# mLSTM projections in three rounded products: second query group, values and keys, by spans of 384 tokens

**Trace summary.** How to read it: one execution, slowest core, us unless ns; L and a number is a source line. 1 busy time by engine, 2 the same in 40 slices (tenths; PEclk the granted TensorE clock), 3 DMA queues, 4 the chain that set the end, 5 groups by cost and what they waited for, 6 DMA issues and landing times. The chain is left out here.

```text
span 2143.0 us, 31045 instructions
## 1 busy us (share of the span) xinstructions
PE 1948.6 (91%) x8581; PEld 1320.2 (62%) x8582; DVE 1225.0 (57%) x1818; ACT 1027.3 (48%) x1478; POOL 746.7 (35%) x764
## 2 busy tenths in 40 slices
PE   4787998999998899599999999999999999999980
PEld 2344444558898455366776776767777777666760
DVE  2376445200678579785566566556656656555556
ACT  3354542100224211265666666666666666665652
POOL 4211000000004114444656544346656663335340
PEclk8899999999999899699999999999999999999995
DMA  8742100110103322535975998975688788987854
GB/s 258 236 140 99 58 20 20 49 39 17 15 1 122 110 89 89 196 127 199 290 274 137 318 339 255 305 213 150 193 258 249 240 269 286 301 284 254 284 141 179
DMA packets 108984, 380.62 MB, mean 178 GB/s; under 512 B 28413, under 2 KB 42749, under 8 KB 83965
## 3 DMA queue, kind: packets, MB, share of 16 engines
q1 hardware_dynamic: 62508, 261.05, 32.9%
q0 software_dynamic: 46128, 118.81, 21.8%
q10 hardware_dynamic: 290, 0.02, 0.0%
HBM read 336.59 MB, written 81.45 MB: 195 GB/s over the span
## 5 line engine op out<-in xcount | busy, mean ns | idle before, releaser
L1961 DVE TENSOR_TENSOR wupl<-big,wuph 128x2048 fp32r<-128x2048 f32 x234 | 525.9, 2289 | 453.4 <-ACT wuph L1899 449.3
L1899 ACT ACTIVATE wuph<-big 128x2048 fp32r (+1 forms) x234 | 435.9, 1916 | 8.5 <-SPq L1639 5.0
L1824 PE MATMUL bank<-w,hT 128*128 (+1 forms) x920 | 414.1, 593 | 0.5 <-issue 0.5
L1803 PE MATMUL bank<-wuph,xTh 128*128 128x512 f32 x928 | 371.7, 401 | 6.5 <-DVE xTl L1970 6.3
L1803 PE MATMUL bank<-wuph,xTl 128*128 128x512 f32 x928 | 364.5, 393 | 0.0
L1803 PE MATMUL bank<-wupl,xTh 128*128 128x512 f32 x928 | 363.3, 392 | 0.0
L1737 POOL DMA_INDIRECT yacc_scratch<-y,idx_s x106 | 208.8, 1969 | 411.7 <-issue 369.7
L1824 PEld LDWEIGHTS bank<-w,hT 128*128 128x128 f32 x920 | 166.0, 190 | 166.0 <-issue 165.9
L1889 ACT ACTIVATE y<-bank 128x512 f32<-128x512 f32 x115 | 68.8, 598 | 286.0 <-PE bank L1824 246.0
L1803 PEld LDWEIGHTS bank<-wuph,xTh 128*128 128x128 f32 x928 | 175.7, 189 | 42.1 <-issue 8.5
L1803 PEld LDWEIGHTS bank<-wuph,xTl 128*128 128x128 f32 x928 | 174.4, 188 | 37.0
(11 more groups left out here) (347 smaller groups left out, 2494.0 us busy)
## 6 DMA issues: line engine op xcount, KB each, us to landing
big<-in_exp_w SPq DMA_DIRECT2D x128, 1024.0 KB, 9.1
w<-in_exp_w SPq DMA_DIRECT2D x64, 1024.0 KB, 8.7
wada<-in_w_ada POOLq DMA_DIRECT2D x16, 1024.0 KB, 6.5
wada<-in_w_ada SPq DMA_DIRECT2D x4, 2048.0 KB, 12.2
wg<-in_w_in SPq DMA_DIRECT2D x8, 1024.0 KB, 5.6
x<-x_scratch SPq DMA_DIRECT2D x9, 512.0 KB, 4.1
x_scratch<-x SPq DMA_DIRECT2D x9, 512.0 KB, 3.6
hn_scratch<-hn SPq DMA_DIRECT2D x9, 512.0 KB, 2.9
```

The lines of the kernel that those rows point to most:

```text
L1803: mm = pe.matmul(b_up[j][:, :], x[:, k, :], w[:, :, k, :], start=(k == 0 and i == 0), stop=(k == KT - 1 and i == 2))
L1824: mm = pe.matmul(b_down[half][:, :], hT[:, i, :], w2[:, at, i, half * 512:(half + 1) * 512].rearrange("p s n -> p (s n)"), start=(i == 0), ...
L1899: act.activation(part13(wup[j][0], half), raw13(e % WSLOT, half), ACT.Copy).then_inc(w_high, 1)
L1961: dve.tensor_tensor(part13(wup[j][1], half), raw13(e % WSLOT, half), part13(wup[j][0], half).bitcast(F32), ALU.subtract).then_inc(w_low, 1)
```

**Timings so far.**

- time, median of 3 runs: 2145.06 us (2141.28 to 2153.23)
- profiled execution, own time: 2144.8 us
- profiled execution, span: 2143.0 us
- mean granted TensorE clock: 0.963
- TensorE matmul busy: 1948.6 us (91%)
- VectorE busy: 1225.0 us (57%)
- ScalarE busy: 1027.3 us (48%)

**Task.**

```python
hn = rmsnorm(x, lp['norm1']) * (1 + sc1) + sh1          # 1152 x 1024
z = (hn @ lp['w_in']).astype(jnp.float32)
q, k, v, o, gt, xr, gr = jnp.split(z, cuts, axis=-1)    # q, k, v, o: 512 columns each
q, k, v = heads(q), heads(k) * (ML_HEAD ** -0.5), heads(v)
```

**Patch.** The first query group stays as it is. The second query group, the two value groups and the two key groups (15 parts: five groups, each for three spans of 384 tokens) are computed as three fp32r products. ScalarE writes the high part of each weight group (`part_high`) and of each of the 8 slices of the input span (`high`); VectorE writes the low parts (`part_rest`, `rest`), those of the weights in place of the loaded weights. Each weight group is loaded three times, once for each span. The parts lie at fixed offsets in memory of other tiles that isn't in use at that time: the states' tile `S`, the block-diagonal weights, the first part of `yT` and three rows of `hbuf`. So the states are loaded after the last-but-one part, the input's high slices wait for the gelu, and the gelu is reordered (the affine step moves from VectorE to ScalarE).

```diff
+        SPAN = 3 * P
+        NSPAN = N // SPAN
+        PARTS = [QC + 256, VC, VC + 256, KC, KC + 256]
+        NP, NG = len(PARTS), len(PARTS) * NSPAN
+        loads = [QC] + PARTS * NSPAN + [OC, OC + 256]
...
+        w_hi = [at(f"w_hi{j}", [P, KT, 256], offset)[:, :, :] for j, offset in enumerate((m.at_big + 4 * KT * N, at_S))]
+        w_lo = [at(f"w_lo{j}", [P, KT, 256], offset)[:, :, :] for j, offset in enumerate(m.at_wg)]
+        x_hi = at("x_hi", [P, KT, SPAN], m.at_yT)
+        x_lo = [at(f"x_lo{j}", [P, 3, SPAN], m.at_hbuf + 4 * N * row) for j, row in enumerate((3, 1, 0))]
...
@@ SyncE
+            sp.wait_ge(w_used, NG)
+            for d in range(2):
+                sp.dma_start(S[:, 1, d, :, 0:P], a["state_mlstm_C"][0, 0, d].rearrange("h d e -> d h e")).then_inc(s_state, 16)
...
@@ TensorE
+            def features(i):
+
+                s, first_part, last_part = i // NP, i % NP == 0, i % NP == NP - 1
+                wh, wl = w_hi[i % 2], w_low(i)
+                for c in range(2):
+                    bank = ring.fill()
+                    cs = slice(c * P, (c + 1) * P)
                     for k in range(KT):
+                        if first_part and c == 0:
+                            pe.wait_ge(x_low, KT * s + k + 1)
+                        for n, (w, x) in enumerate(((wh, span_high(k)), (wh, span_low(k)), (wl, span_high(k)))):
+                            mm = pe.matmul(bank[:, 0:SPAN], w[:, k, cs], x, start=(k == 0 and n == 0), stop=(k == KT - 1 and n == 2))
+                        if last_part and c == 1 and k < KT - 1:
+                            mm.then_inc(x_used, 1)
+                    ring.filled(mm)
+
+            def tokens(i):
+
+                wh, wl = w_hi[i % 2], w_low(i)
+                for t in range(3):
+                    bank = ring.fill()
+                    ts = slice(t * P, (t + 1) * P)
+                    for k in range(KT):
+                        for n, (x, w) in enumerate(((span_high(k), wh), (span_high(k), wl), (span_low(k), wh))):
+                            mm = pe.matmul(bank[:, 0:256], x[:, ts], w[:, k, :], start=(k == 0 and n == 0), stop=(k == KT - 1 and n == 2))
+                    ring.filled(mm)
+
+            for i in range(NG):
+                pe.wait_ge(g_low, i + 1)
+                (tokens if i % NP in (1, 2) else features)(i)
+                used()
...
@@ ScalarE
+            def part_high(i):
+                landed(act, 1 + i)
+                if i >= 2:
+                    act.wait_ge(w_used, i)
+                act.activation(w_hi[i % 2], buf(1 + i)[:, :, :], ACT.Copy).then_inc(g_high, 1)
+
+            def high(s, k):
+                if s == 0:
+                    act.wait_ge(gelu_out, k // 3 + 1)
+                elif k < KT - 1:
+                    act.wait_ge(x_used, (KT - 1) * (s - 1) + k + 1)
+                else:
+                    act.wait_ge(w_used, NP * s + 1)
+                act.activation(span_high(k), span_raw(s, k), ACT.Copy).then_inc(x_high, 1)
...
+            for i in range(NG):
+                if i + 1 < NG:
+                    part_high(i + 1)
+                part_out(i, 0)
+                s = i // NP + 1
+                if i % NP == NP - 1 and s < NSPAN:
+                    for k in range(KT - 1):
+                        high(s, k)
+                    part_out(i, 1)
+                    high(s, KT - 1)
+                else:
+                    part_out(i, 1)
+                if i % NP in (1, 2):
+                    part_out(i, 2)
...
@@ VectorE
+            def part_rest(i):
+                dve.wait_ge(g_high, i + 1)
+                dve.tensor_tensor(w_low(i), buf(1 + i)[:, :, :], w_hi[i % 2].bitcast(F32), ALU.subtract).then_inc(g_low, 1)
+
+            def rest(s, k):
+                if s == 0 and k // 3 == 1:
+                    dve.wait_ge(gelu_out, RT - 1)
+                dve.wait_ge(x_high, KT * s + k + 1)
+                dve.tensor_tensor(span_low(k), span_raw(s, k), span_high(k).bitcast(F32), ALU.subtract).then_inc(x_low, 1)
```

More of the change, by code:

```diff
@@ L88, in shape_constants, with next_address @@
     return c, row, col
+def next_address(nc):
+    return -(-nc.sbuf_base // 32) * 32
 class Steps:
@@ L899, in stage_mlstm @@
         v = sb("v", [P, NT, H, P + 1])
+        at_S = next_address(nc)
         S = sb("S", [P, 2, 2, H, P + 1])
@@ L917, in stage_mlstm, with span_high, span_low, span_raw @@
         w_in = a["w_in"][0].rearrange("(k p) n -> p k n", p=P)
-        groups = [QC, QC + 256, KC, KC + 256, VC, VC + 256, OC, OC + 256]
+        SPAN = 3 * P
[3 more added lines that the diff above has]
+        loads = [QC] + PARTS * NSPAN + [OC, OC + 256]
+        O_AT = 1 + NG
+        at = lambda name, shape, offset: nc.alloc_sbuf_tensor_at(name, shape, F32R, offset=offset)
+        w_hi = [at(f"w_hi{j}", [P, KT, 256], offset)[:, :, :] for j, offset in enumerate((m.at_big + 4 * KT * N, at_S))]
+        w_lo = [at(f"w_lo{j}", [P, KT, 256], offset)[:, :, :] for j, offset in enumerate(m.at_wg)]
+        x_hi = at("x_hi", [P, KT, SPAN], m.at_yT)
+        x_lo = [at(f"x_lo{j}", [P, 3, SPAN], m.at_hbuf + 4 * N * row) for j, row in enumerate((3, 1, 0))]
+        g_high, g_low, x_high, x_low, x_used = (sem(n) for n in ("part_high", "part_low", "span_high", "span_low", "span_used"))
+        def span_high(k):
+            return x_hi[:, k, :]
+        def span_low(k):
+            return x_lo[k // 3][:, k % 3, :]
+        def span_raw(s, k):
+            return m.hnT[:, k, s * SPAN:(s + 1) * SPAN]
+        def w_low(i):
+            return w_lo[(RG_GROUPS + 1 + i) % NW]
         order = [(0, 0), (1, 0)]
@@ L937, in out_gate @@
             return m.yT[:, 0:H, c * P:(c + 1) * P]
-        first = 3 * 2 * H + NT
+        first = 2 * len(SPANS) + NSPAN * (3 * 2 + 2 * 3)
         def buf(g):
@@ L957, in _ @@
         def _(sp):
-            for g, c0 in enumerate(groups):
+            for g, c0 in enumerate(loads):
                 if g < 2:
@@ L963, in _ @@
                 sp.dma_start(buf(g)[:, :, :], w_in[:, :, c0:c0 + 256]).then_inc(s_w[(RG_GROUPS + g) % NW], 16)
[L964 to L968, removed]
+            sp.wait_ge(w_used, NG)
+            for d in range(2):
+                sp.dma_start(S[:, 1, d, :, 0:P], a["state_mlstm_C"][0, 0, d].rearrange("h d e -> d h e")).then_inc(s_state, 16)
+                sp.dma_start(S[:, 1, d, :, P:P + 1], a["state_mlstm_n"][0, 0, d].rearrange("h (d o) -> d h o", o=1),
+                             allow_slow_non_contiguous=True).then_inc(s_state, 16)
             sp.wait_ge(unit_done, 2)
@@ L986, in _ @@
             pool.memset(v[:, :, :, P:P + 1], 1.0).then_inc(pset, 1)
+            pool.wait_ge(w_used, NG)
             pool.memset(S[:, 0, :, :, :], 0.0).then_inc(pset, 1)
@@ L1005, in used @@
                 pe.sem_inc(w_used, 1)
[L1007 to L1010, removed]
+            landed(pe, 0)
+            for c in range(2):
                 for t0, nt in SPANS:
@@ L1013, in _ @@
                     for k in range(KT):
-                        mm = pe.matmul(bank[:, 0:nt], buf(g)[:, k, (mt % 2) * P:(mt % 2 + 1) * P], m.hnT[:, k, t0:t0 + nt],
+                        mm = pe.matmul(bank[:, 0:nt], buf(0)[:, k, c * P:(c + 1) * P], m.hnT[:, k, t0:t0 + nt],
                                        start=(k == 0), stop=(k == KT - 1))
                     ring.filled(mm)
[L1017 to L1023, removed]
-                    for k in range(KT):
-                        mm = pe.matmul(bank[:, j * 256:(j + 1) * 256], m.hnT[:, k, t * P:(t + 1) * P],
-                                       buf(g + j)[:, k, :], start=(k == 0), stop=(k == KT - 1))
-                ring.filled(mm)
+            used()
@@ L1032, in half_gate @@
                 if i in (0, 2):
-                    landed(pe, 6 + j)
+                    landed(pe, O_AT + j)
                 bank = ring.fill()
                 for k in range(KT):
-                    mm = pe.matmul(bank[:, 0:256], m.hnT[:, k, c * P:(c + 1) * P], buf(6 + j)[:, k, :],
+                    mm = pe.matmul(bank[:, 0:256], m.hnT[:, k, c * P:(c + 1) * P], buf(O_AT + j)[:, k, :],
                                    start=(k == 0), stop=(k == KT - 1))
                 ring.filled(mm)
[L1040 to L1045, removed]
             for n in range(-1, U + 3):
@@ L1104, in square, with affine @@
                 act.activation(m.gt[i % 2], m.yT[:, i, :], ACT.Square).then_inc(gelu_sq, 1)
+            def affine(i):
+                act.wait_ge(gelu_sq, (1, 2, 5, 7)[i])
+                act.activation(m.gt[i % 2], m.gt[i % 2], ACT.Identity, scale=0.044715, bias=m.ones[:, 0:1]).then_inc(gelu_sq, 1)
             def tanh(i):
@@ L1108, in tanh, with head_rows, part_out @@
                 act.activation(m.gt[i % 2], m.gt[i % 2], ACT.Tanh, scale=0.7978845608028654).then_inc(gelu_a, 1)
+            def head_rows(dst, scale, h, t0, nt):
+                bank = ring.drain()
```

(76 more changed lines are left out.)

**After the run.** Faster: a run takes 0.99% less time than it did.

The changed kernel takes 2125.98 us (median of six runs, 2124.05 to 2127.84) against 2143.17 us before (median of six, 2140.87 to 2153.23). The ratio is 0.9901 with a 95% interval of 0.9882 to 0.9919, which is 21 us less (17 to 25 us). The difference of the medians is 17.2 us; the kernel before scatters over 12 us, so the interval is the better figure.

A forecast was written before the change was run, and what follows sets the result against it. TensorE was taken as the limit: feature and value parts 76 + 53 = 129 us, plus 5, 3 and 4 us, make 141 us in place of 158 us, 17 us less; predicted 2128 us, range 2117 to 2141 us.

The forecast's parts named there:

- TensorE as the limit: Before the change, one 256-column group over all tokens: TensorE busy 31.69 of 32 us, so 158 us of its time at stake.
- The splitting: Rounding a weight part, 1.9 us on ScalarE and 2.3 us on VectorE, stays hidden against 8.4 us for a part.
- The rate of the rounded products: In the 15 parts: columns at 2.4 GHz plus 15 ns, 0.175 us for 384 columns and 0.122 us for 256.
- Weight loads in every product, the strongest way to a slower kernel: Each rounded product pays its own 188 ns load: 864 loads take 162 us, kernel near 2161 us; slower by over 0.5% 0.08.
- The ends of parts: TensorE waits for its last product at each of 15 part ends: 5 us added.
- The span changes and the start: 3 us for two span changes, new x parts following slice by slice; 4 us for gelu freeing memory and late state load.

**Why the prediction was right.**

The prediction was 2128 us (2117 to 2141), from 17 us less time on TensorE; the time is 2125.98 us, and the ratio of 0.9901 (0.9882 to 0.9919) is 21 us less.

**The main cause: three rounded products take less TensorE time than one fp32 matmul.** The second query group, the values and the keys took 157.6 us and now take 134.5 us, at full granted clock before and after. With the structure of the changed kernel and fp32 matmuls in place of the rounded products, they took 163.35 us, and the kernel was no faster than before (ratio 1.0012, 0.9994 to 1.0031). So the arithmetic gives 28.8 us, and the structure that it needs takes back 5.7 us.

**TensorE as the limit: right.** It is busy 129.92 of the 134.50 us. The splitting was to stay hidden, and it does: the extra 32 us of VectorE and 31 us of ScalarE in this stretch stay beside it, and for the rest of a weight part VectorE waits for ScalarE's high part, 75 us in all.

**The rate of the rounded products: right.** From the expert stage, where such a product of 512 columns starts every 0.228 us, I took the columns at 2.4 GHz and 15 ns more: 0.175 us for 384 columns, 0.122 us for 256. The chip took 0.171 to 0.177 us and 0.118 to 0.120 us, so all the products of the 15 parts together take 126 us where 129 were forecast. Three of them are 0.51 to 0.53 us for 384 columns and 0.35 to 0.36 us for 256. An fp32 matmul is recorded as two passes; from start to start one took 0.323 us for 384 columns and 0.216 us for 256 with fp32 matmuls in the new structure, which makes 0.65 and 0.43 us for the matmul. The Trainium skill, FP8 and Floating Point Precision, section TensorE Precision Notes, says that true fp32 takes four passes; the 0.43 us are about four times the 107 ns of 256 columns at 2.4 GHz, so the trace agrees in the sum, though it records only two passes.

**Weight loads in every product, the strongest way to a slower kernel: it did not happen.** At 188 ns a load that is paid each time would have made 162 us of loads and, with 12 us of waits, a kernel of 2161 us. The prediction held against it that transposes, each with a load of its own, start every 0.11 us in the kernel before. That held: the loads are listed at 188 ns, yet value products start every 120 ns or less, and with the value products put back to fp32 the parts took 10.8 us more. The Trainium skill, TensorE: Matmul & The Clock Gate, section The mechanism, says that weight loads overlap with matmuls in flight only where their row groups differ; a few lines above, the same section also lets a load for the background weight buffer run ahead. The first of these, taken alone, does not fit this trace: all loads fill the whole 128 rows, and the step of 120 ns leaves 13 ns beyond the columns.

**The ends of parts: right in kind, a little small.** 15 waits for the last product were put at 5 us; the step at an end is 0.46 us longer than an ordinary one and the first step behind it 0.08 us, which makes 8 us for 15. The kernel before had four such ends in this stretch; eleven more make 6 us by these steps, an estimate that covers the 5.7 us that the structure costs.

**The span changes and the start, 3 and 4 us: mis-sized, nearly all of it.** At the two changes of the token span TensorE waited 0.3 us each, no more than at any other end of a part: at the first change ScalarE rounded seven of the eight slices of the new span (414.57 to 418.23 us) while TensorE still worked on the old one, whose last product started at 417.85 us, and the eighth behind that. The first part waited 0.3 us, for TensorE's own last product, and not for the gelu. The states were requested from 499.6 us on and landed within 6.0 us of each issue, while the out gate's first products (from 508.14 us) followed the last part with the 0.3 us of any part's end. These 7 us are, but for half a us, the gap between the 141 us of the forecast and the 134.5 us measured; the 3 us that the ends took beyond the forecast and the 3 us that the products took less cancel.

**Why the predicted time came out so close all the same.** The projections gave 23.1 us where 17 were forecast, but the traced span fell by only 18.6 us: in that pair of traces the expert stage, which the change does not touch, took 1182.1 us against 1175.9 us. In second traces it took 1180.0 and 1172.9 us. The timed runs of the two variants (no gain with fp32 throughout, 13 us with fp32 for the values alone) do not show a steady loss of that size. So the nearness to 2128 us is partly luck: two terms that were too careful, and scatter of another stage in the other direction. What stays open is whether a few us of the expert stage's scatter belong to the change; the interval of 17 to 25 us holds the full 23.1 us.

**What to carry to other kernels.**

Where TensorE limits a stage of fp32 matmuls and the other engines have room, three rounded products are worth a trial: here they took 0.36 us against 0.43 us for 256 columns and 0.52 us against 0.65 us for 384, and the splitting stayed hidden. Take the rate of the new products from a stage that already runs them, as start-to-start steps and not as listed durations, and then count what the structure costs by itself, here 6 us of 29 us. Handing over slice by slice, at the change of a span, cost no more than an ordinary end of a part; and before a gain is laid to the end of the kernel, compare the stages that were not touched between repeated traces.

**What the runs showed of the hardware that was not expected.**

A rounded product took its columns at 2.4 GHz plus 11 to 17 ns at 256, 384 and 512 columns alike (0.118 to 0.120, 0.171 to 0.177 and 0.228 us), with a new weight load of a listed 188 ns in each, while an fp32 pass of 256 columns in the kernel before showed a step of 0.216 us (62 us for 9 x 32 passes), which is only 2 ns over two cycles per column. The kernel before scattered over 16 us in 22 runs (2139.66 to 2155.17 us), the changed one over 5 us in 7 (2122.99 to 2127.84 us); with the new structure and fp32 matmuls throughout it was 15 us in 10 runs, with fp32 for the values alone 8 us in 6. No run here says why.
